# Stage ends of a two-layer decoder step: one meeting of the engines instead of two, and semaphore numbers that rest for a stage

**Profiler page.** How to read it: one execution, slowest core, us unless ns; L and a number is a source line. 1 busy time by engine, 2 the same in 40 slices (tenths; PEclk the granted TensorE clock), 3 DMA queues, 4 the chain that set the end, 5 groups by cost and what they waited for, 6 DMA issues and landing times. The chain is left out here.

```text
span 3205.6 us, 58388 instructions
## 1 busy us (share of the span) xinstructions
PE 2988.4 (93%) x24863; PEld 2842.2 (89%) x24863; DVE 1342.7 (42%) x2775; ACT 967.1 (30%) x1593; POOL 55.4 (2%) x32
## 2 busy tenths in 40 slices
PE   6999998899779999999989999888995999899998
PEld 5999998778579898999989999887883998899998
DVE  4232334355364454333343333443563735533334
ACT  3222222344342233222232222332443313322222
POOL 0000000000030000000000000000000200000000
PEclk8999998999889899999999999999997999999999
DMA  7745324442452436223256422263216325233232
GB/s 267 236 133 178 92 80 148 104 122 61 99 137 80 123 103 223 87 86 88 82 180 204 159 86 86 80 180 121 74 41 169 100 66 160 66 89 90 86 89 72
DMA packets 525540, 378.77 MB, mean 118 GB/s; under 512 B 43780, under 2 KB 470682, under 8 KB 524004
## 3 DMA queue, kind: packets, MB, share of 16 engines
q1 hardware_dynamic: 494346, 307.24, 33.4%
q10 hardware_dynamic: 30938, 67.85, 5.9%
HBM read 344.25 MB, written 39.07 MB: 120 GB/s over the span
## 5 line engine op out<-in xcount | busy, mean ns | idle before, releaser
L213 DVE TENSOR_TENSOR w_lo<-w_raw,w_hi 128x1024 fp32r<-128x1024 f32 (+1 forms) x390 | 483.0, 1239 | 1101.4 <-ACT w_hi L208 1101.1
L208 ACT ACTIVATE w_hi<-w_raw 128x1024 fp32r<-128x1024 f32 (+1 forms) x390 | 405.7, 1041 | 1320.2 <-PE pa L225 682.2
L225 PE MATMUL pa<-nhi,w_hi 128*128 128x272 f32 x1408 | 296.8, 292 | 22.6 <-DVE nlo L268 20.8
L225 PE MATMUL pa<-nhi,w_lo 128*128 128x272 f32 x1408 | 293.2, 290 | 0.0
L225 PE MATMUL pg<-nhi,w_hi 128*128 128x272 f32 x1408 | 292.9, 289 | 0.0
L225 PE MATMUL pg<-nhi,w_lo 128*128 128x272 f32 x1408 | 292.8, 290 | 0.0
L225 PE MATMUL pa<-ghi,w_hi 128*128 128x272 f32 x1408 | 291.5, 288 | 1.3 <-DVE glo L827 1.3
L225 PE MATMUL pa<-nlo,w_hi 128*128 128x272 f32 x1408 | 292.5, 289 | 0.0
L225 PE MATMUL pg<-nlo,w_hi 128*128 128x272 f32 x1408 | 292.2, 289 | 0.0
L225 PE MATMUL pa<-ghi,w_lo 128*128 128x272 f32 x1408 | 291.4, 288 | 0.0
L225 PE MATMUL pa<-glo,w_hi 128*128 128x272 f32 x1408 | 290.2, 288 | 0.0
(11 more groups left out here) (350 smaller groups left out, 4560.5 us busy)
## 6 DMA issues: line engine op xcount, KB each, us to landing
w_raw<-in_ffn_w_in SPq DMA_DIRECT2D x352, 192.0 KB, 2.8
ada_raw<-in_ada_w ACTq DMA_DIRECT2D x26, 2048.0 KB, 9.8
w_raw<-in_w_in SPq DMA_DIRECT2D x156, 192.0 KB, 3.0
w_raw<-in_ffn_w_out SPq DMA_DIRECT2D x128, 192.0 KB, 2.7
w_raw<-in_ffn_w_in SPq DMA_DIRECT2D x176, 128.0 KB, 2.9
ada_raw<-in_ada_w SPq DMA_DIRECT2D x10, 2048.0 KB, 12.0
w_raw<-in_ffn_w_out SPq DMA_DIRECT2D x160, 128.0 KB, 2.4
w_raw<-in_w_in SPq DMA_DIRECT2D x94, 128.0 KB, 3.2
```

The lines of the kernel that those rows point to most:

```text
L208: act.activation(self.hi[slot][:, 0:k, :], self.raw[slot][:, 0:k, :], ACT.Copy).then_inc(self.hi_done, 1)
L213: dve.tensor_tensor(self.lo[slot][:, 0:k, :], self.raw[slot][:, 0:k, :], self.hi[slot][:, 0:k, :].bitcast(F32), ALU.subtract).then_inc(sel ...
L225: mm = pe.matmul(out[:, half, 0:HALF], w[slot][:, k0 + n, :], x[:, n, half * HALF:(half + 1) * HALF], start=(n == 0 and w is self.hi and x ...
```

**Timings so far.**

| What | Value |
|---|---|
| Time, median of 3 runs | 3206.34 us (3205.73 to 3209.38) |
| The profiled execution | 3207.35 us, span 3205.6 us |
| Mean granted TensorE clock | 0.955 |
| PE busy | 2988.4 us (93%) |
| PEld busy | 2842.2 us (89%) |
| DVE busy | 1342.7 us (42%) |
| ACT busy | 967.1 us (30%) |
| POOL busy | 55.4 us (2%) |

**Computes.**

```python
for l in range(DEPTH):                     # DEPTH = 2, D_MODEL = 1024, D_FF = 2816
    n = modulate(rmsnorm(x, norm_g[l, 0]), shift[:, 0], scale[:, 0])
    x = x + 0.5 * gate[:, 0] * swiglu(n, ffn_w_in[l, 0], ffn_w_out[l, 0])
    n = modulate(rmsnorm(x, norm_g[l, 1]), shift[:, 1], scale[:, 1])
    qa, kva, ga, qb, fb, ib, gb, ma, mb = jnp.split(n @ w_in[l], splits, axis=-1)
    ...
    o_a, new_win = nsa_mixer(...)          # compressed + selected + window attention
    o_b, s_new = hgrn2_mixer(...)          # gated linear recurrence, in chunks
    merged = jax.nn.sigmoid(ma) * (o_a @ w_branch_nsa[l]) + jax.nn.sigmoid(mb) * (o_b @ w_branch_hgrn[l])
    x = x + gate[:, 1] * (merged @ w_out[l])
    n = modulate(rmsnorm(x, norm_g[l, 2]), shift[:, 2], scale[:, 2])
    x = x + 0.5 * gate[:, 2] * swiglu(n, ffn_w_in[l, 1], ffn_w_out[l, 1])
return rmsnorm(x, final_g), ...
```

**Change tried.** The helper no longer calls `nc.all_engine_barrier`. SyncE clears the semaphores after the Block as before, with no meeting behind the clear. The semaphore numbers of a stage are not given back when it ends but when the next stage ends, so two stages in a row never use the same number; stage n+2 may take those of stage n. The last stage's numbers are never given back. The meeting at the end of each Block stays.

```diff
+resting = []
+
+
 @contextmanager
 def stage(nc, *names):
 
-    with ExitStack() as ctx:
-        sems = [ctx.enter_context(nc.semaphore(f"{n}_{nc.next_id()}")) for n in names]
-        yield sems
-        for run in runs([s.num for s in sems]):
-            nc.sync.sem_clear(run)
-        nc.all_engine_barrier(sem_only=True)
+    ctx = ExitStack()
+    sems = [ctx.enter_context(nc.semaphore(f"{n}_{nc.next_id()}")) for n in names]
+    yield sems
+    for run in runs([s.num for s in sems]):
+        nc.sync.sem_clear(run)
+    while resting:
+        resting.pop().close()
+    resting.append(ctx)
```

**Estimate beforehand.** TensorE is busy for 93% of the span, but stage ends are bounded by a serial chain from VectorE's release. Removing 18 second meetings of 0.37 us takes 6.7 us off 3206.3: 3199.7 us, range 3196.8 to 3202.8.

**After the run.** The edit hardly moved the run time (-0.29%).

| Kernel | Median | Lowest to highest | Runs |
|---|---|---|---|
| before | 3206.34 us | 3202.02 to 3218.22 | 13 |
| changed | 3197.13 us | 3190.55 to 3204.29 | 13 |

The ratio is 0.9971, with a 95% interval of 0.9959 to 0.9983. Of 3206.3 us that is 9.3 us less (5.5 to 13.1). The profiled execution took 3196.55 us, with a span of 3194.9 us and a mean granted clock of 0.957.

What follows compares the result with a forecast made beforehand.

Steps and rivals of the forecast that it cites:

- Where the gain arrives: At a stage end, a serial chain: whatever VectorE's release gains, TensorE's first product gains too; 0.3 to 0.4 us.
- The count: Second meetings in the stage helper: 36 events on each engine, so 18 stage ends, 17 with a stage behind them.
- the size of one meeting: Span from release to release at a stage end, removed with the second meeting: 0.3 to 0.4 us, summed as 0.37.
- SyncE's clears off the path: After each Block SyncE still clears, 42 ns each, 33 in all; only SyncE's own first issue stands behind them.
- The term that may be too small: At all stage ends, any gain beyond the removed meetings' own spans; the sum of 6.7 us held none.
- The rival: Stages start at other throttle phases, half clock lasting some hundred ns longer after each of 17 ends: about 3208 us; slower 0.04.

**Why the prediction was right, and which term may be too small.**

What was forecast was 3199.7 us, in a range of 3196.8 to 3202.8: the second of two meetings of all engines goes at each of 18 stage ends, 0.37 us each. What was measured is 3197.13 us, within the range but close to its lower edge (3196.8); 9.3 us less (5.5 to 13.1) where 6.6 was named.

- **The main cause is the removed meeting.** With the meeting put back alone, behind the clear, and the semaphore numbers still resting, the kernel took 3204.12 us, beside 3204.06 for the kernel before and 3195.23 for the change on the same chip; the difference from the kernel before was +1.0 us (-2.2 to +4.5). The span between the Block's release and the second one, 0.368 us at the first feed-forward stage's end, came back with it.
- **Where the gain arrives was right.** VectorE's idle time at the first feed-forward stage's end fell from 0.74 to 0.38 us and TensorE's from 4.92 to 4.55: the chain from the release through VectorE to the first product is serial, so all of it is gained there.
- **The count was right, the size of one meeting only on average.** The 18 spans are 0.295 to 0.587 us and sum to 7.06 us; 6.6 us of it reached the first operations and the end, beside 18 x 0.37 = 6.7. The rows that the prediction went by gave 0.3 to 0.4 us; 0.37 is what one meeting with one clear in it measured. The prediction had SyncE's clears off the path. After the change they are: behind the second HGRN stage ScalarE's first operation starts 0.08 us after the Block's release, ahead of five clears. Before it they were not, and the sum left that out: SyncE arrived at the second meeting after its clears, so that stage end took 0.587 us from release to release where ends with one clear took 0.367 to 0.373. At one end nearly nothing came: behind the last feed-forward stage the final stage's first operation started 0.555 us after the Block's release before and 0.477 after; why stays open.
- **The term that may be too small is the time beyond the meetings' own spans,** set to zero. Both comparisons of the change gave 9 us, though each interval (5.5 to 13.1 and 5.8 to 12.2) holds 6.7. With twelve more meetings at every end the time rose by 93.9 us (89.1 to 98.7) where their spans sum to 82.8, and with four more by 34.6 (29.8 to 39.1) where they sum to 27.3. The intervals of both lie above the sums. But with twelve more before the long stages alone it rose by 31.1 (25.0 to 37.2) for 36.6, with no excess. So the time beyond the spans is there in some kernels, and it does not grow in proportion to their number: 7 us for four meetings, 11 for twelve.
- **The rival had the wrong sign, and the rest goes with the throttle.** It said that the stages would start at other phases of the throttle, which grants TensorE full or half clock, and that this would take the gain back, at 3208 us. Nothing was taken back: the time at half clock, worked out from each run's span and mean granted clock, was 15 us less with the change (mean clock 0.9576 over 12 runs) than in the kernel before (0.9554 over 23), of which the removed waits are 7 at most. It rose by 39 and 93 us with four and twelve more meetings everywhere, more than the waits, and by 24 us with twelve more before the long stages alone, less than the waits: each time off the way that the time is. The run times thus bear it out in sign; in size it is an estimate good to a few us. One place shows it in the traces. With added waits directly ahead of it the HGRN stage took 203.5 to 204.1 us at a mean granted clock of 0.89 in 5 of 6 cases, and without them 201.0 to 201.6 us at 0.90 to 0.91 in 9 of 10. The 3 us between them are TensorE's busy time (183.1 to 183.7 us against 180.1 to 180.7), the part at 1.2 GHz in place of 2.4 being longer (44 us against 37 to 40). The Trainium skill, "TensorE: Matmul & The Clock Gate", section "Part 1: The HAM clock gate (the "warmup" mystery)", says that the default state is throttled and that activity releases it; by that rule more idle time ahead of a stage would leave more of it throttled, and the HGRN rows agree (0.89 against 0.90 to 0.91), while no other stage shows it.
- **What stays open** is whether the 2 to 3 us that the change won beyond 6.7 would come again for the same reason or are scatter. They go with a higher granted clock, but no run shows why fewer waits gave one. The HGRN stage does not explain it: the kernel before had one long HGRN stage of two (2.6 us) and the change none of four, but the kernel with the meeting put back had none of two either. Twelve more meetings at the ends of the projection, rows, attention, samples and HGRN stages alone cost 50.7 us (43.9 to 57.1), where their spans sum to 46.8; with the 31.1 us of the long stages that is 81.8 us, not the 93.9 of both at once. Single profiles do not tell either: apart from the meetings, the span was 3198.5 us in the profile of the kernel before, with TensorE busy at half clock for 190.0 us, and 3190.6 in that of the kernel with the meeting put back, which does the same work, with 179.5 us.

**What to carry to other kernels.**

The price of a meeting of all engines on a serial stage end can be read off as the span from one release to the next, and it is worth as much as the number of stages makes of it: 0.37 us x 18 gave 6.7 of about 9 us here. Not all of a span need arrive, as the last feed-forward stage's end shows (0.08 of 0.447 us). A meeting that only guards the clearing of semaphores can go if the numbers rest for one stage, as long as another meeting comes before they are used again. For changes this small the comparison needs a kernel with the part put back on the same chip, and one with the part multiplied: with twelve more meetings at each end, the price stood clear of a scatter from run to run of some 15 us. Even then the time rose by 93.9 us where the waits themselves were 82.8, so the granted clock of all runs, and not of the profiled one alone, belongs beside it.

**What the runs showed of the hardware.**

- A meeting of the five engines on semaphores alone took 0.367 to 0.373 us from release to release with one clear in it, and repeated ones 0.37 to 0.38 us each, thirteen in a row 4.99 us (first feed-forward stage's end). The Trainium skill, "Runtime: NRT & Kernel Launch", section "The launch sequence", has about 355 ns for the pass over five engines in the runtime's own barrier; the 0.367 to 0.373 us here are 3 to 5% above that, though no row here shows that barrier.
- Clears cost 30 to 93 ns each on SyncE. Meetings with one took 0.367 to 0.373 us, with two 0.369 to 0.426, with three 0.447 and with five 0.587.
- With no meeting behind it, SyncE issues its first DMA 0.164 us after the Block's release where it was 0.433 us (first feed-forward stage's end): it is issued 0.27 us earlier, less than the 0.37 us that the other engines gain, and the clear stays ahead of it. Behind five clears (second HGRN stage's end) it was issued 0.80 us after the release where it was 0.65: later than before.
- The same HGRN stage, with 1392 matmuls, takes 201 or 204 us, and the granted clock of the stretch (0.90 to 0.91, or 0.89) tells which.
- TensorE's busy time in a trace follows the clock: with the same 24863 matmuls it was 2988.4 us with 190.0 us of them at half clock, 2981.6 with 177.2 after the change, and 2979.6 with 172.8 in the second profile of the change. The busy time less half of its half-clock part is 2893 us in all three.
